# Granting the layers' first PSUM banks earlier, and moving one mean-square product eight pairs later

## What was changed

VectorE's grant of the first banks moves from behind the sums of squares to just behind its copy of the root's row out of bank 0. In the first feed-forward of the first layer alone, the mean-square product moves from between the blocks to the middle of block 1, between the eight pairs of `a0` and the eight of `a1`. Nothing is added or left out.

```diff
@@ first_pairs (TensorE)
                     pe.wait_ge(lo_ready, splits.ready(tile_name, 1, l))
+                    from_experts = l == 0 and i == 0
                     for b in range(2):
-                        if b:
+                        if b and not from_experts:
                             mean_square(3 * l + (i + 1), i == 2)
                         cols = slice(P * b, P * (b + 1))
                         order = [(k, q) for k in range(KD) for q in range(2)]
                         for k, q in order if b == 0 else sorted(order, key=lambda kq: kq[1]):
                             if b == 0 and q == 0:
                                 pe.wait_ge(h_lo_ready, l * 24 + (8 * i + k + 1))
+                            if from_experts and (b, k, q) == (1, 0, 1):
+                                mean_square(3 * l + (i + 1), i == 2)
                             dst = bank[groups.bank(names[q]) + b]
@@ the end of the experts (VectorE)
             step(dve.tensor_copy(rstd_row[:], inverse_root(4, bank[0])))
+            dve.sem_inc(emptied["dve"], groups.per["dve"])
+
             def low(n, k, gain):
...
             for k in range(1, KD):
                 add_square(0, k, 0)
-            dve.sem_inc(emptied["dve"], groups.per["dve"])
```

## What the kernel has to compute

```python
x = x + gate_f * rmsnorm(moe, g_post_ffn[l])          # end of the first block
...
def rmsnorm_2(x, g):
    xf = x.astype(jnp.float32)
    var = jnp.mean(xf * xf, axis=-1, keepdims=True)
    return (xf * lax.rsqrt(var + EPS) * g.astype(jnp.float32)).astype(x.dtype)

def swiglu_ffn(h, w_up, w_down):
    u = h @ w_up
    a, b = jnp.split(u, 2, axis=-1)
    return (jax.nn.silu(a) * b) @ w_down
...
for l in range(2):
    x = x + 0.5 * swiglu_ffn(rmsnorm_2(x, norm_ffn1[l]), ffn1_w_up[l], ffn1_w_down[l])
    x = x + hybrid_mixer(rmsnorm_2(x, norm_mix[l]), ...)
    x = x + 0.5 * swiglu_ffn(rmsnorm_2(x, norm_ffn2[l]), ffn2_w_up[l], ffn2_w_down[l])
```

## Baseline

| what | before |
|---|---|
| device time, median of 3 runs | 2313.67 us (2313.07 to 2315.28) |
| profiled execution, span | 2312.3 us |
| TensorE (PE) busy | 2014.7 us, 87% |
| VectorE (DVE) busy | 1018.0 us, 44% |
| ScalarE (ACT) busy | 727.7 us, 31% |
| DMA, mean over the span | 284 GB/s |

### Profiler output for the unedited kernel

How to read it: one execution, slowest core, us unless ns; L and a number is a source line. 1 busy time by engine, 2 the same in 40 slices (tenths; PEclk the granted TensorE clock), 3 DMA queues, 4 the chain that set the end, 5 groups by cost and what they waited for, 6 DMA issues and landing times.

```text
span 2312.3 us, 30721 instructions
## 1 busy us (share of the span) xinstructions
PE 2014.7 (87%) x12679; PEld 1488.8 (64%) x12680; DVE 1018.0 (44%) x1136; ACT 727.7 (31%) x799; POOL 28.3 (1%) x23
## 2 busy tenths in 40 slices
PE   7997877777777777776699999999999999999999
PEld 6886333333333333333378899998888889998888
DVE  5653000000000000000277786877777767777776
ACT  3542000000000000000144446554444444745443
POOL 0000000000000000000000002000000000200000
PEclk9996978788887778887899999999999999999999
DMA  8784999999999999999935665455565566545554
GB/s 318 250 333 177 382 430 427 430 427 430 427 429 427 430 427 430 427 430 427 403 136 171 163 207 178 159 198 191 149 210 182 160 186 210 183 151 196 183 161 131
DMA packets 233161, 657.03 MB, mean 284 GB/s; under 512 B 6948, under 2 KB 121956, under 8 KB 208484
## 3 DMA queue, kind: packets, MB, share of 16 engines
q1 hardware_dynamic: 233060, 655.62, 74.1%
HBM read 654.54 MB, written 1.05 MB: 284 GB/s over the span
## 4 chain that ended last, share of the span: by engine, by line
issue 85%; PE 13%; DVE 1%; POOL 1%; ACT 0%; DVEq 0%; POOLq 0%; ACTq 0%
PE psum L1219 3%; PE psum L1220 2%; PE psum L1241 2%; PE psum L1242 2%; PE psum L1243 2%; PE psum L1320 2%; PE psum L1321 1%; DVE ring_r L2151 1%; PE psum L1287 0%; POOL work L742 0%; ACT ring_r L1624 0%; PE psum L1288 0%; POOL work L741 0%; POOL work L743 0%; DVE x L2447 0%
## 5 line engine op out<-in xcount | busy, mean ns | idle before, releaser
L2151 DVE TENSOR_TENSOR ring_r<-ring,ring_r 128x2048 fp32r<-128x2048 f32 (+2 forms) x182 | 452.7, 2518 | 100.7 <-ACT ring_r L1624 100.0
L1624 ACT CAST ring_r<-ring 128x2048 fp32r<-128x2048 f32 (+2 forms) x180 | 360.1, 2041 | 289.4 <-PE psum L1321 121.7
L1219 PE MATMUL psum<-work_r,ring_r 128*128 128x512 f32 x1280 | 446.3, 394 | 3.3 <-DVE ring_r L2151 3.3
L1220 PE MATMUL psum<-work_r,ring_r 128*128 128x256 f32 x1280 | 357.7, 279 | 0.0
L1219 PEld LDWEIGHTS psum<-work_r,ring_r 128*128 128x128 f32 x1280 | 239.8, 187 | 59.1 <-issue 3.9
L1136 PE MATMUL psum<-ring,work 128*32 128x512 f32 x1280 | 185.2, 716 | 101.2 <-DMA ring<-in_w_up_e_dram 101.2
L1241 PE MATMUL psum<-work_r,ring_r 128*128 128x256 f32 x928 | 263.7, 284 | 2.5 <-DVE ring_r L2151 2.5
L1242 PE MATMUL psum<-work_r,ring_r 128*128 128x256 f32 x928 | 262.4, 283 | 0.0
L1243 PE MATMUL psum<-work_r,ring_r 128*128 128x256 f32 x928 | 262.0, 282 | 0.0
L1320 PE MATMUL psum<-work_r,ring_r 128*128 128x512 f32 x704 | 247.9, 397 | 3.2 <-DVE ring_r L2151 3.2
L1220 PEld LDWEIGHTS psum<-work_r,ring_r 128*128 128x128 f32 x1280 | 241.5, 189 | 0.0
(11 more groups left out here) (301 smaller groups left out, 2388.4 us busy)
## 6 DMA issues: line engine op xcount, KB each, us to landing
ring<-in_w_up_e_dram SPq DMA_DIRECT2D x48, 2048.0 KB, 28.6
ring<-in_ffn_w_up_dram SPq DMA_DIRECT2D x41, 2048.0 KB, 8.0
work<-in_w_gate_e_dram SPq DMA_DIRECT2D x32, 2048.0 KB, 11.6
ring<-in_w_gate_e_dram SPq DMA_DIRECT2D x32, 2048.0 KB, 14.2
ring<-in_w_down_e_dram SPq DMA_DIRECT2D x32, 2048.0 KB, 36.6
work<-in_w_down_e_dram SPq DMA_DIRECT2D x32, 2048.0 KB, 30.3
ring<-in_w_in_dram SPq DMA_DIRECT2D x25, 2048.0 KB, 8.2
ring<-in_ffn_w_down_dram SPq DMA_DIRECT2D x32, 1408.0 KB, 7.0
```

The costliest lines, as they stand in the source:

```text
L1219: pe.matmul(dst, w_hi[:, k, cols], h_both(k), start=(k == 0), stop=False)
L1220: mm = pe.matmul(dst[:, 0:S], w_lo[:, k, cols], h_hi_[:, S * k:S * (k + 1)], start=False, stop=(k == KD - 1))
L1624: act.copy(hi_unit(name, unit), raw_unit(name, unit)).then_inc(hi_ready, 1)
L2151: dve.tensor_tensor(lo_unit(name, unit), raw_unit(name, unit), hi_unit(name, unit).bitcast(F32), ALU.subtract).then_inc(lo_ready, 1)
```

## A guess before measuring

TensorE was taken to bound the kernel from 1148 us. Of 8.2 us gained in the first blocks, weight splits leave 7.6, then 6.3: 2313.67 - 6.3 = 2307.4 us, range 2305.6 to 2309.4.

## Timing with the edit

About level: a run takes 0.37% less time than it did.

| what | before | after |
|---|---|---|
| device time, median | 2313.67 us (7 runs, 2311.38 to 2318.23) | 2307.05 us (7 runs, 2301.53 to 2308.42) |
| ratio after / before | | 0.9963, 95% interval 0.9953 to 0.9973 |
| profiled execution, span | 2312.3 us | 2306.1 us |

The change makes the kernel faster, by about 0.4%. The two medians lie 6.6 us apart; the ratio of the comparison puts the gain at 8.6 us (2313.67 x 0.0037), with 6.2 to 10.9 us as the interval, and so the time at 2305.1 us, half a microsecond under the low end of the forecast.

What follows compares the result with a forecast made beforehand.

Steps and rivals of the forecast that it cites:

- the step on the lead: From the fifth group to the kernel's end: engines that split have slack, so the 6.3 us lead lasts, giving 2307.4 us.
- The grant drops out as a wait, chunks never hold the pairs up: First pair of the first feed-forward: starts at 1154.8 instead of 1161.57 us, four of eight chunks ready, others outpacing the pairs.
- Both blocks run at the full clock: First 32 pairs: blocks take 5.8 and 6.1 us without the lower-clock start, ending near 1166.7 instead of 1174.9 us.
- The mean square waits for nothing in its new place: Middle of block 1: product comes near 1163.4 us, after the sums end at 1161.86; between the blocks it would have waited.
- The low weights, split by VectorE, come hardly earlier and take about 1.9 us of the 8.2 us won in the first two groups back: Third and fifth groups: low weights ready at 1167.3 and near 1179.6 us, leaving 7.6, then 6.3 us of the gain.
- the forecast's groups of 5.6 us: Two groups behind the first two: each takes 5.6 us from 1167.3 us, so they end at 1178.5 us.

## Looking back

### Why the step on the lead missed, and what else held

**The main cause.** VectorE's grant, which TensorE needed before its first pair, stood behind eight low parts and seven sums that those banks don't depend on. TensorE idled 6.8 us there. With the grant behind the copy of the root's row the first pair starts at 1154.45 instead of 1161.57 us in the profiles, and the first pair of the fifth group, `a2`, 5.9 us earlier when measured from that copy (31.42 instead of 37.31 us; a second pair of profiles gave 31.42 and 37.32). This distance, from the start of the copy to `a2`, is called the ruler below. The grant moved alone gave the same: 2309.03 against 2314.13 us, ratio 0.9973, and 31.44 us on the ruler. The mean-square product moved alone gave nothing: ratio 1.0003, with an interval of 0.9991 to 1.0016.

**The grant drops out as a wait, chunks never hold the pairs up:** held. There is no gap between the last warming matmul and the first pair, and none in the first block, the 16 pairs that follow the chunks of the input.

**Both blocks run at the full clock:** held. Before, the granted clock was 0.64 from 1162 to 1166 us, behind the 6.8 us of idling; after, 1.00. Keeping TensorE warm until the late grant, with 54 more warming matmuls, brought 1.5 us in the first 16 pairs (5.73 instead of 7.21 us) and 1.2 of the 5.9 us on the ruler (36.15 instead of 37.31), so the idle stretch itself, not the clock that it lowered, is the larger part. The Trainium skill, "TensorE: Matmul & The Clock Gate", section "What's actually happening", says that the throttled clock is the default state and that activity releases it; this trace agrees, with 0.64 behind the idle stretch and 1.00 where the warming matmuls run into the pairs.

**The mean square waits for nothing in its new place:** held, and it turned out to be worth nothing by itself. Left in its old place with the early grant, behind the first 16 pairs, it makes TensorE wait 1.61 us for the sums; but the fifth group waits for its low weights until the same moment (1180.02 with the copy 0.18 us later, against 1179.82).

**The low weights, split by VectorE, come hardly earlier and take about 1.9 us of the 8.2 us won in the first two groups back:** held in kind; its terms were off by tenths. Forecast were low weights ready at 1167.3 and 1179.6 us; the third and fifth groups started at 1167.48 and 1179.82. The two waits were forecast at 0.6 and 1.1 us and were 1.16 and 0.81. These forecast terms add up to 6.5 us left (8.2 - 0.6 - 1.1), not to the 6.3 that the forecast went on with; 6.3 is what comes out with the start that `a2` really had before, 1185.86, in place of the 1186.1 that the forecast's groups of 5.6 us give. The ruler shows 5.9: `a2` started 0.2 us later than forecast, and the copy came 0.15 us earlier in that execution. With ScalarE's first cast, which feeds the split, let past a wait that it didn't need, both waits of TensorE vanished and the ruler fell by another 1.6 us to 29.86.

**The lead lasts to the end, so the time is 2307.4 us, with 2305.6 to 2309.4 as the range:** this step failed, in its size. The lead does last: behind `a2` the first two profiles need 1126.4 and 1126.3 us. But the forecast took the 1126 us behind `a2` for a constant, with no term for how they vary, and they aren't a constant: seven profiles, of the two kernels and of variants with the same work there, needed 1121.8 to 1127.6 us. The first ratio, 0.9963, means 8.6 us and 2305.1 us, below the range; the same kernel timed again gave 0.9983, or 3.9 us, above it. The mean of the two, 0.9973, is 6.2 us, which is also what the grant alone measured, and it agrees with the profiles' 5.9; that it comes so close is partly luck, as each ratio is only known to 2.3 us either way. The missing term is this spread from execution to execution, which a range of 1.9 us to either side did not allow for. The runs of the kernel before, 2311.38 to 2318.23 us, show it.

**What the spread is made of.** Two things in the traces make up most of it. Behind three waits of 2.3 to 2.7 us, which TensorE has in the layers of either kernel, the granted clock fell in some executions and not in others, and the pairs at the lower clock cost 2.1 to 5.3 us in all; the two profiles of the change stand at either end. And pairs at the full clock ran at one of two spacings, 0.3467 or 0.3534 us, which cost 2.4 to 6.3 us over the shorter one. With both taken off, the seven profiles need 1116.8 to 1118.7 us, a spread of 1.9 instead of 5.8 us.

**What stays open.** Why the first timing came out at 8.6 us and the second at 3.9 is not shown, since only one execution of each set has a profile. What chooses the spacing, and whether the clock falls behind a given wait, was not tried. By an estimate from the two spacings and the counts in the profile (1280 + 704 + 128 pairs in the layers), all long against all short would be 14 us (2112 x 0.0067).

### What to carry to other kernels

Put a grant behind the last instruction that really reads the buffer, not at the end of the block of code it belongs to; then look at what the consumer waits for next, because the gain that stays is set by the next thing that did not move (here two splits of weights, which left 5.9 us of some 8). An instruction moved alongside to avoid a wait may be worth nothing when that wait only comes out of a later one. And before a range is drawn around a difference of a few microseconds, compare two profiles of the same program: the stretches that the change does not touch tell how far the time moves by itself. Here two profiles of one program differed by 1.3 and 1.6 us in such a stretch.

### What the runs showed of the hardware that was not expected

TensorE ran the same unbroken stream of pairs (512 and 256 columns, both at a granted clock of 1.00) at one of two pitches, 0.3467 or 0.3534 us a pair, 1.9% apart. Between 1200 and 1280 us none of the eight executions left its pitch: six ran at the short one, and two (with the grant moved alone, and with the longer warming) at the long one, 232 and 227 matmuls of 512 columns in the same 80 us (231, 229 and 224 records stand in three of the six, whose traces have small gaps). Elsewhere the same program took the other pitch in another execution: 228 and 232 matmuls from 1560 to 1640 us. For the same pair the Trainium skill, "TensorE: Matmul & The Clock Gate", section "Back-to-back issue gap", has 518 and 262 cycles for isolated matmuls at the full clock; by an estimate from that page this is 0.325 us, and both measured pitches are longer, so the measurements are used here.

The granted clock, too, was not a matter of the program alone. Behind a wait of 2.66 us it stayed at 1.00 (1738 to 1744 us) in one execution of the change, and behind the same wait, 2.29 us long in another execution, it was 0.72 (1737 to 1743 us).
